# Expert-weight casts in packets of 4,096 bytes, and three more casts during the dense output stage

## The diff under test

The pattern of a cast is rewritten: rows of 2048 elements are now taken with the index `a` outermost, so that neighbouring packets are not neighbours in memory, and each packet writes 4,096 bytes. Before, source and copy were each one contiguous block. Three more matrices (numbers 65, 67, 69, of experts 21, 22 and 23) are cast by GpSimd right after matrix 0 is loaded, in the dense output stage, and are read from the copies in the expert stage.

```diff
-        EARLY = [i for i in range(3 * N_EXP) if i % 2][:32]
+        ODD = [i for i in range(3 * N_EXP) if i % 2]
+        EARLY, LATE = ODD[:32], ODD[32:35]
         OWN_CASTS = 0
 
         def experts_bf16_pool(g, first, n):
             for i in EARLY[first:first + n]:
-                e, k = divmod(i, 3)
-                src = (w_ge, w_ue, w_de)[k][e * 512:(e + 1) * 512, :]
-                dst = wb_d[k][e * 128:(e + 1) * 128, :].rearrange("p (a n) -> (p a) n", a=4)
-                g.dma_start(out=dst, in_=src).then_inc(*J("conv", i))
+                cast_pool(g, i, "conv")
+
+        def cast_pool(g, i, name):
+            e, k = divmod(i, 3)
+            src = (w_ge, w_ue, w_de)[k][e * 512:(e + 1) * 512, :].rearrange("(p a) n -> a p n", a=4)
+            dst = wb_d[k][e * 128:(e + 1) * 128, :].rearrange("p (a n) -> a p n", a=4)
+            g.dma_start(out=dst, in_=src).then_inc(*J(name, i))
...
@@ wout_pool
             weights_pool(g, 0)
+            for i in LATE:
+                cast_pool(g, i, "late")
...
@@ weights_pool
-            if k == "e" and 3 * at + n in EARLY:
+            if k == "e" and 3 * at + n == LATE[0]:
+                g.wait_ge(*W("late", LATE[-1]))
+            if k == "e" and 3 * at + n in EARLY + LATE:
                 g.dma_start(out=ring[slot], in_=wb_d[n][at * 128:(at + 1) * 128, :]).then_inc(*J("ring%d" % slot, i))
```

## The computation

```python
def hybrid_mixer(...):
    ...
    mixed = sigmoid(g_a) * (out_a @ w_proj_a) + sigmoid(g_b) * (hm @ w_proj_b)
    return mixed @ w_out                      # the dense output stage

def hier_moe(h, ...):                         # D = 2048, 32 experts, D_FF = 512
    ...                                       # top group of 4, then top 2 of its 8 experts
    for gi in range(N_GROUPS):
        sl = slice(gi * EXP_PER_GROUP, (gi + 1) * EXP_PER_GROUP)
        hg = jnp.einsum('td,edf->tef', t, w_gate_e[sl])
        hu = jnp.einsum('td,edf->tef', t, w_up_e[sl])
        act = jax.nn.silu(hg) * hu * comb[:, sl, None]
        out = out + jnp.einsum('tef,efd->td', act, w_down_e[sl])
```

## Where the time went without the edit

| | before |
|---|---|
| median of 3 runs | 3029.46 us (3026.64 to 3052.32) |
| profiled execution, its own time | 3053.67 us |
| its span, slowest core (4) | 3052.1 us |
| spans of the 8 cores | 2982.8 to 3052.1 us |
| PE busy | 2424.0 us (79%) |
| VectorE / ScalarE / GpSimd busy | 1117.7 / 1045.1 / 498.0 us |
| mean granted TensorE clock, core 4 | 0.875 |
| DMA: landed bytes, packets, mean rate | 476.85 MB, 87453, 156 GB/s |
| HBM read / written | 880.49 MB / 161.60 MB |
| casts DRAM to DRAM | 32, issued 632.5 to 1643.1 us, landing after 25.8 / 47.0 / 91.2 us (min / median / max) |

### Its profile

How to read it: one execution, slowest core, us unless ns; L and a number is a source line. 1 busy time by engine, 2 the same in 40 slices (tenths; PEclk the granted TensorE clock), 3 DMA queues, 4 the chain that set the end, 5 groups by cost and what they waited for, 6 DMA issues and landing times.

```text
span 3052.1 us, 42657 instructions; the slowest of 8 cores (2982.8 to 3052.1 us)
## 1 busy us (share of the span) xinstructions
PE 2424.0 (79%) x15160; PEld 1410.2 (46%) x15160; DVE 1117.7 (37%) x1988; ACT 1045.1 (34%) x1819; POOL 498.0 (16%) x588
## 2 busy tenths in 40 slices
PE   1399879887778777769989994977889899787876
PEld 1244434333333333324434444755667676565654
DVE  1636544245556656631111463311222222221211
ACT  3115422256666666631101222322323233222321
POOL 1000000011011111010000002413232423232311
PEclk9577767778999989979999996988989999898987
DMA  9979998179998887297997548998999898999996
GB/s 201 159 129 186 181 129 155 41 87 136 132 124 118 130 115 102 59 136 129 150 140 133 156 167 218 197 210 211 200 212 222 204 223 195 176 161 171 170 172 114
DMA packets 87453, 476.85 MB, mean 156 GB/s; under 512 B 40440, under 2 KB 40824, under 8 KB 59024
## 3 DMA queue, kind: packets, MB, share of 16 engines
q0 software_dynamic: 73056, 420.46, 79.4%
q1 hardware_dynamic: 14192, 53.65, 5.8%
HBM read 880.49 MB, written 161.60 MB: 341 GB/s over the span
## 4 chain that ended last, share of the span: by engine, by line
PE 39%; DMA 37%; ACT 8%; issue 7%; DVE 6%; POOL 1%; DVEq 0%; another core or an unknown queue 0%; ACTq 0%; POOLq 0%; SPq 0%
DMA D_out<-big 25%; PE ps L470 19%; PE ps L1259 5%; DMA big<-D_w_up_e 4%; PE ps L1858 4%; PE ps L2251 3%; DMA big<-D_x_ctx 3%; DMA big<-D_w_pab 2%; DMA big<-D_xs,big 2%; PE ps L1543 1%; PE ps L1544 1%; ACT big L2282 1%; DMA big<-D_w_head 1%; PE ps L1563 1%; PE ps L1558 1%
## 5 line engine op out<-in xcount | busy, mean ns | idle before, releaser
L470 PE MATMUL ps<-big 128*128 128x512 bf16 (+3 forms) x2880 | 679.5, 398 | 41.1 <-DMA big<-D_w_pab 15.5
L2251 PE MATMUL ps<-big 128*128 128x256 bf16 x4992 | 594.7, 283 | 117.0 <-DVE big L2311 65.4
L2251 PEld LDWEIGHTS ps<-big 128*128 128x128 bf16 x4992 | 503.5, 101 | 212.5 <-issue 133.5
L470 PEld LDWEIGHTS ps<-big 128*128 128x128 bf16 (+2 forms) x2880 | 283.7, 104 | 412.1 <-issue 205.3
L2282 ACT ACTIVATE big<-ps,big 128x256 bf16<-128x256 bf16 x624 | 288.8, 596 | 429.3 <-PE ps L2231 429.3
L2311 DVE SCALAR_TENSOR_TENSOR big<-ps,big 128x512 f32<-128x512 f32 x312 | 220.9, 747 | 355.5 <-DMA D_out<-big 277.7
L2265 PE MATMUL ps<-big 128*128 128x512 bf16 x1248 | 288.2, 386 | 9.8 <-ACT big L2282 7.8
L1259 PE MATMUL ps<-big 128*128 128x512 bf16 x1024 | 277.1, 409 | 12.6 <-DMA big<-D_w_head 6.5
L2304 DVE TENSOR_TENSOR big<-ps,big 128x512 bf16<-128x512 f32 x78 | 53.9, 692 | 535.5 <-PE ps L2251 437.0
L2185 POOL DMA_INDIRECT D_out<-big x78 | 124.7, 1598 | 679.5 <-DVE big L2311 462.3
L2265 PEld LDWEIGHTS ps<-big 128*128 128x128 bf16 x1248 | 121.3, 100 | 160.3 <-issue 33.3
(11 more groups left out here) (319 smaller groups left out, 2575.7 us busy)
## 6 DMA issues: line engine op xcount, KB each, us to landing
big<-D_w_down_e POOLq DMA_DIRECT2D x22, 2048.0 KB
big<-D_w_gate_e POOLq DMA_DIRECT2D x21, 2048.0 KB
big<-D_w_up_e POOLq DMA_DIRECT2D x21, 2048.0 KB
big<-D_w_ada POOLq DMA_DIRECT2D x12, 2048.0 KB, 25.0
big<-D_w_ada POOLq DMA_DIRECT2D x24, 1024.0 KB, 22.5
D_bf_up<-D_w_up_e POOLq DMA_DIRECT2D x11, 2048.0 KB, 50.1
D_bf_gate<-D_w_gate_e POOLq DMA_DIRECT2D x11, 2048.0 KB, 58.3
big<-D_bf_up POOLq DMA_DIRECT2D x11, 2048.0 KB
```

The source lines that it names most:

```text
L470: i = pe.matmul(bank(b)[0:m, 0:n], w[:, kc, m0:m0 + m], rhs[:, kc, t0:t0 + n], start=(kc == 0), stop=(kc == nk - 1))
L2251: i = pe.matmul(bank(b)[:, h * CAP:(h + 1) * CAP], w[:, kc, fc * 128:(fc + 1) * 128], xgT[s % 2][:, kc, :], start=(kc == 0), stop=(kc == K ...
```

## Expected

The prediction took the mixture-of-experts stage to be bound by the DMA engines. It summed -16 us (expert stage), +3 us (output stage) and -2 us (projection stage) to -15 us, forecasting 3014 us, range 2988 to 3034.

## On the chip

The kernel now needs 2.1% more time.

The changed kernel took 3102.79 us (median of 4 runs, 3096.23 to 3170.71), the kernel before 3040.89 us beside it. The ratio is 1.021, 95% interval 1.013 to 1.029: slower by 2.1%, where 3014 us had been forecast. In some executions the cores of one half of the chip show a lower granted clock and take some per cent longer; the medians include them and the ratios leave them out, so a ratio is not the quotient of two medians.

What follows compares the result with a forecast made beforehand.

Steps and rivals of the forecast that it cites:

- the smaller packets of the 32 older casts change little: Heads and projection stages: the heads' casts are off the path, and 2 us come back from PE's 15.5 us wait for D_w_pab.
- The strongest way to the other side: Projection stage: less efficient 4,096-byte casts delay loads, and late casts still run at 1814 us; then about 3045 us.
- these loads of before near 1814 us: Dense output stage: late casts should finish before the loads of matrices 1 to 5 are let go near 1814 us.
- Three us of delay in the output stage: Dense output stage: the three late casts delay the transfers of x there, allowed at 3 us.
- A cast was put at 12 us of all engines: Dense output stage: by the float32 rate a cast costs about 12 us of all engines, three casts 37 us.
- free time was read as 80 us: Dense output stage: DMA shares of 0.5 and 0.4 in two slices leave some 80 us free for the casts.
- Sixteen us won in the expert stage: Expert stage: three more matrices read from bf16 copies save 5.3 us each, 16 us together.
- the DMA share of 1.03: Expert stage: the DMA share was read as 0.89 to 1.03 from 2000 us on, so transfers bind it.

## Afterwards

### Why the prediction was wrong

**It forecast 15 us faster; the kernel is 2.1% slower.** The main cause is in the step that said the smaller packets of the 32 older casts change little, worth 2 us back in the projection stage. That step treated the change as one of packet size. The new pattern puts a dimension of 4 outermost, and that confines each cast to 4 of the core's 16 DMA engines: with a cast alone in flight the changed kernel shows a DMA share of 0.26 at 54 GB/s. In a kernel that runs nothing but casts, one takes 43.4 us in this form, against 20.6 us as one block and 19.6 us with the same packets under an outermost dimension of 16. A load of a matrix issued right behind such a cast landed after 52.1 us, behind the form with 16 after 30.4 us, and while it waited the share stood at 0.28: its last part queues on the engines of the cast. The loads of the projection stage stand behind casts in the same way. PE's wait for D_w_pab, the weights of that stage, grew from 15.5 to 70.9 us, and the stage from 354.0 to 404.2 us. With the new pattern on the 32 older casts alone and no late casts the kernel took 1.019 of the time before; with 16 outermost in place of 4, and the late casts kept, 1.000, and the projection stage 355.8 us. So that cause is shown in both directions.

The Trainium skill states this rule on the page DMA: Bandwidth & Descriptors, in the section Why a DMA increments its semaphore by 16 and not by 1: the number of engines is the largest up to 16 that divides the slowest dimension, not 1, of both patterns. This case's traces agree: casts by themselves with an outermost dimension of 2, 4, 8 and 16 show shares of 0.15, 0.27, 0.53 and 1.00.

**The strongest way to the other side** had been named as less efficient casts in packets of 4,096 bytes, with projection loads late and the late casts still running when the first expert loads start, at 3045 us. It pointed at the right stage, but its mechanism fell: with 16 outermost the same packets cost the projection stage under 2 us (355.8 against 354.0), and four casts in flight take 79.4 us in the changed form against 76.7 us as blocks. Nor did the late casts reach the expert loads: on the slowest core of the changed kernel the last one landed at 1888.6 us and the loads were issued from 1897.2 us. (The forecast put these loads of before near 1814 us; the trace has them at 1824.4 us.)

**Three us of delay in the output stage** was the second step that failed. It measured +19.5 us in the changed kernel, +24.2 us with 16 outermost, and +36.2 us with all casts as blocks, so the late casts cost this stage in every form; with all casts as blocks the kernel took 1.007 of the time before. With the split alone, without late casts, it took 117.9 us, as before. Two sizes were off. A cast was put at 12 us of all engines, from the rate at which the expert stage loads float32 into SBUF; alone it takes 19.6 to 20.6 us, so three take some 59 us or more. And free time was read as 80 us from two slices that reach beyond the stage; over 121 us that hold the stage the share before was 0.60, which leaves 48 us. With 16 outermost the share of the stage is 0.89 over 151 us, that is 134 us of all engines against 73 before: 61 us more, near the 59 us of the three casts. What has to wait are SyncE's transfers of x, out and xs, which set the pace once they are late (median us from issue to landing in the last column):

```profile
big<-D_x_own SPq DMA_DIRECT2D x8, 1024.0 KB, 11.8
D_out<-big SPq DMA_DIRECT2D x7, 1024.0 KB, 19.9
D_xs<-big SPq DMA_DIRECT2D x6, 512.0 KB, 19.4
```

These are the changed kernel's, core 2, 1750 to 1893 us; before, the three landed after 6.2, 4.9 and 2.9 us. VectorE waited 68.9 us for x in place of 14.4, and freed PE's banks late: PE waited 19.3 us for it, and 48.1 us in one piece with the casts as blocks.

**Sixteen us won in the expert stage** was right in mechanism and near in size: 20.8 us in the changed kernel, 15.6 us with 16 outermost and 18.5 us with blocks. These are differences of single traces: with the split alone and no late casts the same stage read 9.7 us longer than before. The win of the changed kernel is about the 19.5 us that its output stage lost; in the two other forms the output stage lost more than was won. One reading behind this term was slightly off and nothing hangs on it: the DMA share of 1.03 belongs to 1930 to 2000 us, from 2000 to 3000 us it lies between 0.89 and 1.01.

What stays open: the stretch up to the end of the heads is 10 us longer in both kernels with outermost 4, 1336.9 and 1338.0 us, against 1327.4 before and 1331.2 and 1323.0 with the two other forms. The casts of that stretch have the same form, but the cores of one trace differ by up to 49 us there, so the cause is only argued.

### What to carry to other kernels

When a DMA's pattern is rewritten, look at the outermost dimension before the packet size: here a DMA share that stood at 2, 4 or 8 sixteenths while one transfer was in flight (0.15, 0.27 and 0.53) meant that it used only that many engines, and what was queued behind it there waited, however free the others were. Judge spare DMA time over the stage itself, and price a background transfer by a row of its own kind; a mean share below 1 does not say that a double-buffered stream beside it keeps its pace. Before work is moved out of a transfer-bound stage, compare its engine time with what the other stage has free: here some 59 us went into 48, and the 16 to 21 us won cost 20 to 36 us there.

### What the runs showed of the hardware

A confined cast also sends many tiny packets. In the stretch where the cast with outermost 4 begins (3.8 us of core 1 in the kernel that runs casts alone) the trace has:

```profile
DMA packets 1557, 0.04 MB, mean 11 GB/s; under 512 B 1548, under 2 KB 1548, under 8 KB 1557
```

That is near 1536, which is 12 engines times the 128 rows that each of the four working ones gets; the profile does not say which engines sent them. It adds up exactly in the whole kernels. The changed kernel has 94248 packets under 512 B, the one with 16 outermost and the same 35 casts 40488: 53760 more, or 35 x 1536. The kernel with 32 casts split by 4 has 89592 against 40440 before: 49152 more, or 32 x 1536. They took at most about 1.1 us of all engines a cast (0.295 of 3.8 us). For the seven casts of the projection stage that is an estimate of under 8 us, beside the 50 us that it lost.

The form of a cast's packets does matter for others on the same engines. In one block the cast moved 2.10 MB in 67 packets, some 31 KB each:

```profile
DMA packets 67, 2.10 MB, mean 117 GB/s; under 512 B 3, under 2 KB 3, under 8 KB 3
```

Its own time hardly depends on it (20.6 us as a block, 19.6 us in packets of 4,096 bytes on all engines). But over the same 60 us of the late casts on core 2, SyncE's transfers landed after 38.9 to 51.6 us beside blocks and after 18.9 to 25.4 us beside the small packets. In the mean of the eight cores SyncE's queue moved 3.1 MB in such 60 us beside blocks and 5.9 MB beside the small packets, and the output stage was 12 us longer with blocks (153.9 against 141.9). The two forms differ in the size and in the order of their packets; that the size is what counts was not tried by itself. The Trainium skill's page DMA: Bandwidth & Descriptors, section SWDGE vs HWDGE vs iDMA, says that an engine switches between its queues at packet boundaries only; these landings agree with it.
